# S5 output in four column groups, and a new order of gelu, exponentials, decay products and retained rows

**Profiler page.** One profiled execution on the slowest core, in us unless ns is written; L12 is line 12 of the kernel. 1 busy time (PEld: TensorE's weight loads), 2 busy tenths in 40 slices (PEclk: granted clock), 3 DMA queues, 4 the chain that ended last, 5 costly groups with the idle time before them and its releaser, 6 DMA issues.

```text
span 1461.4 us, 19738 instructions
## 1 busy us (share of the span) xinstructions
PE 1397.3 (96%) x7157; PEld 1180.5 (81%) x7157; DVE 1174.8 (80%) x1040; ACT 951.0 (65%) x839; POOL 157.8 (11%) x194
## 2 busy tenths in 40 slices
PE   7888999999998899999999999999999999999994
PEld 6777999998786788888878878888888887888883
DVE  5885687545585888888888888888898898889884
ACT  5543534345454677877877787787777777778772
POOL 4941446000310100000000000000000000000001
PEclk9999999999999999999999999999999999999998
DMA  7532677773644899999999999999999999999992
GB/s 283 181 82 92 207 252 253 238 261 132 174 127 154 306 396 395 334 396 393 348 387 396 382 352 394 395 334 394 396 341 391 394 377 354 395 392 343 394 378 103
DMA packets 201216, 449.07 MB, mean 307 GB/s; under 512 B 10224, under 2 KB 33232, under 8 KB 201008
## 3 DMA queue, kind: packets, MB, share of 16 engines
q1 hardware_dynamic: 198320, 441.24, 82.8%
q0 software_dynamic: 2848, 7.21, 2.0%
HBM read 427.85 MB, written 19.40 MB: 306 GB/s over the span
## 4 chain that ended last, share of the span: by engine, by line
PE 84%; DVE 6%; POOL 3%; DMA 3%; ACT 3%; issue 1%; SPq 0%; ACTq 0%; POOLq 0%; DVEq 0%
PE psum L1508 26%; PE psum L1510 26%; PE psum L1509 26%; PE psum L1826 2%; DVE wlo L1334 1%; DVE llo L1010 1%; ACT whi L936 1%; DMA par<-in_params 1%; DMA ringA<-in_ffn_w_gate 1%; DMA ringA<-in_ffn_w_down 1%; ACT L936 1%; PE psum L1497 0%; PE psum L1623 0%; PE psum L1797 0%; PE psum L1622 0%
## 5 line engine op out<-in xcount | busy, mean ns | idle before, releaser
L1334 DVE TENSOR_TENSOR wlo<-ringM,whi 128x2048 fp32r<-128x2048 f32 x240 | 547.6, 2292 | 87.5 <-ACT whi L936 87.5
L936 ACT ACTIVATE whi<-ringM 128x2048 fp32r<-128x2048 f32 x240 | 458.3, 1915 | 91.2 <-PE psum L1510 91.2
L1508 PE MATMUL psum<-whi,xgh 128*128 128x512 f32 x896 | 354.3, 395 | 6.6 <-DVE wlo L1334 6.6
L1510 PE MATMUL psum<-whi,xgl 128*128 128x512 f32 x896 | 349.4, 390 | 0.0
L1509 PE MATMUL psum<-wlo,xgh 128*128 128x512 f32 x896 | 348.7, 389 | 0.0
L1334 DVE TENSOR_TENSOR wlo<-ringA,whi 128x2048 fp32r<-128x2048 f32 x96 | 219.3, 2290 | 16.6 <-ACT whi L936 16.0
L1010 DVE TENSOR_TENSOR llo<-ringA,lhi 128x1024 fp32r<-128x1024 f32 x122 | 146.6, 1243 | 104.0 <-ACT lhi L788 103.6
L788 ACT ACTIVATE lhi<-ringA 128x1024 fp32r<-128x1024 f32 x122 | 122.6, 1055 | 154.5 <-PE psum L1510 111.8
L1508 PEld LDWEIGHTS psum<-whi,xgh 128*128 128x128 f32 x896 | 168.3, 188 | 42.6 <-DVE wlo L1334 9.5
L1510 PEld LDWEIGHTS psum<-whi,xgl 128*128 128x128 f32 x896 | 168.1, 188 | 35.8
L936 ACT ACTIVATE whi<-ringA 128x2048 fp32r<-128x2048 f32 x96 | 184.0, 1917 | 19.9 <-PE psum L1510 19.9
(11 more groups left out here) (278 smaller groups left out, 1719.8 us busy)
## 6 DMA issues: line engine op xcount, KB each, us to landing
ringM<-in_moe_w_up SPq DMA_DIRECT2D x96, 1024.0 KB, 9.2
ringM<-in_moe_w_down SPq DMA_DIRECT2D x80, 1024.0 KB, 8.2
ringM<-in_moe_w_gate SPq DMA_DIRECT2D x64, 1024.0 KB, 9.2
ringA<-in_moe_w_gate SPq DMA_DIRECT2D x48, 1024.0 KB, 8.1
ringA<-in_moe_w_down SPq DMA_DIRECT2D x32, 1024.0 KB, 8.9
ringA<-in_w_in SPq DMA_DIRECT2D x20, 1024.0 KB, 5.2
ringA<-in_moe_w_up SPq DMA_DIRECT2D x16, 1024.0 KB, 6.8
ringA<-in_ffn_w_gate SPq DMA_DIRECT2D x11, 1024.0 KB, 6.3
```

What stands on the lines that cost most here:

```text
L936: s.activation(whi[:, mt % RS, :], ringM[mt % RM], ACT.Copy).then_inc(whi_ready, 1)
L1334: v.tensor_tensor(wlo[:, mt % RS, :], ringM[mt % RM], whi[:, mt % RS, :].bitcast(F32), ALU.subtract).then_inc(wlo_ready, 1)
L1508: m(o, ah, bh, start=start, stop=False, skip_group_check=True)
L1510: return m(o, al, bh, start=False, stop=stop, skip_group_check=True)
```

**Old kernel.**

| what | value |
| --- | --- |
| time, median of 3 runs | 1466.76 us (1464.35 to 1471.39) |
| profiled execution, its time and span | 1463.18 us, 1461.4 us |
| busy share of the span | TensorE 96%, VectorE 80%, ScalarE 65%, GpSimd 11% |
| layer 0, S5 output matmuls with their fillers (TensorE) | 96.5 to 105.5 us |
| layer 1, the same | 418.1 to 427.2 us |
| layer 0, eight exps (L857), count product (L1164), reciprocal (L1170) start | 99.44, 102.35, 105.99 us |
| layer 1, count product, reciprocal start | 423.56, 427.20 us |
| layer 0 and layer 1, gelu (L861) starts | 105.70 and 427.33 us |
| layer 0 and layer 1, first matmul of the output projection | 120.69 and 442.31 us |
| 32 S5 kernel matmuls at four row offsets of a bank (L1561), layer 1 | 1.07 us on the chain |
| after 3.19 us of TensorE idle, 81.55 us: two 512-column matmuls (L1582) | 1.98 us; 80 to 93 us has a granted clock of 0.87 |
| two matmuls of the same form at 90.51 us (L1601) | 1.02 us |

**Reference program.**

```python
for layer in range(DEPTH):
    proj = rms_norm(h, norm1_g[layer]) @ w_in[layer]
    qa, ka, va, qr, kr, vr, gr, us = jnp.split(proj, cuts, axis=-1)
    ya = mixer_dilated(qa, ka, va, ...)      # p = exp(scores - m); o = (p / l) @ v
    yr = mixer_retention(qr, kr, vr, gr, ...)  # inner = (q @ k.T * decay) @ v, then a group norm
    yc = mixer_ssm(us, ...)
    h = h + jnp.concatenate([ya, yr, yc], axis=-1) @ w_out[layer]
    ...                                      # channel mixer

def mixer_ssm(...):
    ...                                      # states h_re, h_im by a scan
    y = C_re @ h_re - C_im @ h_im + d_skip * u
    z = jax.nn.gelu(y)                       # 256 tokens x 256 channels
    return z * jax.nn.sigmoid(z @ glu_w + glu_b)
```

**Change tried.** In the S5 output the operands change places: the chunk data is the stationary operand (32 columns), so four groups share a bank side by side on 32 partitions each, and the eight filler matmuls between the groups are gone. y then stands with the chunks on partitions; it goes to the scratch array in four transfers of 64 KB instead of eight of 32 KB, is read back with tokens on the partitions into `zk`, and TensorE turns it and ScalarE copies it to `zT`. On ScalarE the gelu stands ahead of the exps. On VectorE the decay products stand ahead of the wait for the exps, and `low_l` of tile 11 moves behind the row sums of the attention. On TensorE the retained rows stand ahead of the turned probabilities. In layer 0 the copy of `xsb` is made earlier, fourteen filler matmuls are gone, the swap of the states stands behind the attention scores, and twelve fillers follow it where eight did.

```diff
@@ -207,6 +207,7 @@
         xsb = take("xsb", GROUPS, NCH)
         t1 = take("t1", GROUPS, NCH)
         t2 = take("t2", GROUPS, NCH)
+        zk = xsb.rearrange("p a b -> p (a b)").rearrange("p (t n) -> p t n", t=2)
         G = take("G", GROUPS, NCH)
         Hs = take("Hs", GROUPS, NCH + 1)
         zT = take("zT", 2, CH, NCH)
@@ -255,6 +256,10 @@
         rt = take("rt", 320)
         row = take("row", 2 * NT, dtype=I32)
         assert top[0] <= ARENA, top[0]
+
+        y_rows = lambda j: scr_y.rearrange("(t k) (q j c) -> j k q t c", k=NCH, j=4, c=GC)[j]
+        y_part = lambda j: G[NCH * j:NCH * (j + 1), :, :].rearrange("p a b -> p (a b)").rearrange(
+            "p (q t c) -> p q t c", q=4, c=GC)
 
         def C(name, *shape):
             o, n = CO[name]
@@ -375,9 +380,8 @@
             def s5_rows_out(l):
 
                 sp.wait_ge(gelu_ready, l + 1)
-                for t in range(1, CH, 2):
-                    dst = scr_y.rearrange("(g c) (s k) -> s c g k", c=GC, k=NCH)[t]
-                    sp.dma_start(dst, G[GC * t:GC * (t + 1), :, :]).then_inc(y_out_sp, 16)
+                for j in range(1, 4, 2):
+                    sp.dma_start(y_rows(j), y_part(j)).then_inc(y_out_sp, 16)
 
             mixer_tiles(0)
             s5_rows_out(0)
@@ -706,13 +710,11 @@
                                    Kall[0:GC, :, 0:s + 1, :]).then_inc(toep_in, 16)
 
                 pool.wait_ge(gelu_ready, l + 1)
-                ysb = G
-                for t in range(0, CH, 2):
-                    dst = scr_y.rearrange("(g c) (s k) -> s c g k", c=GC, k=NCH)[t]
-                    pool.dma_start(dst, ysb[GC * t:GC * (t + 1), :, :]).then_inc(y_out, 16)
-                pool.wait_ge(y_out, 8 * CH * (l + 1))
-                pool.wait_ge(y_out_sp, 8 * CH * (l + 1))
-                pool.dma_start(zT.rearrange("p f s k -> p f (s k)"),
+                for j in range(0, 4, 2):
+                    pool.dma_start(y_rows(j), y_part(j)).then_inc(y_out, 16)
+                pool.wait_ge(y_out, 4 * CH * (l + 1))
+                pool.wait_ge(y_out_sp, 4 * CH * (l + 1))
+                pool.dma_start(zk,
                                scr_y.rearrange("(f p) n -> p f n", p=P)).then_inc(z_in, 16)
 
                 pool.wait_ge(var_ready, l + 1)
@@ -849,6 +851,9 @@
                     s.activation(qkT[:, 4 + 2 * q:6 + 2 * q, :].rearrange("p a b -> p (a b)"), PB[4 + q],
                                  ACT.Copy).then_inc(qkT_ready, 1)
 
+                act.wait_ge(y_ps, l + 1)
+                s.activation(G.rearrange("p a b -> p (a b)"), PB[7], ACT.Gelu_apprx_tanh).then_inc(gelu_ready, 1)
+
                 for t in range(NT):
                     for hh in range(HEADS):
                         if t == 0 and hh == 0:
@@ -857,13 +862,12 @@
                         s.activation(E[:, hh, c0:c1], E[:, hh, c0:c1], ACT.Exp,
                                      bias=st[:, 88 + 4 * t + hh:89 + 4 * t + hh]).then_inc(exp_ready, 1)
 
-                act.wait_ge(y_ps, l + 1)
-                s.activation(G.rearrange("p a b -> p (a b)"), PB[7], ACT.Gelu_apprx_tanh).then_inc(gelu_ready, 1)
-
                 for hh in range(HEADS):
                     act.wait_ge(pT_ps, 4 * l + hh + 1)
                     s.activation(PT[:, hh, :], PB[2 + hh % 2][:, 0:384], ACT.Copy).then_inc(PT_ready, 1)
 
+                act.wait_ge(zT_ps, l + 1)
+                s.activation(zT.rearrange("p f a b -> p (f a b)"), PB[3], ACT.Copy).then_inc(zT_ready, 1)
                 for j in range(2):
                     act.wait_ge(glu_ps, l + 1)
                     s.activation(sgm[:, j, :, :].rearrange("p a b -> p (a b)"), PB[6][:, 256 * j:256 * j + 256],
@@ -1077,6 +1081,10 @@
                 if l == 0:
                     low_l(BASE[l] + 8)
                     low_l(BASE[l] + 9)
+                flat = lambda w: w.rearrange("p a b -> p (a b)")
+                if l == 0:
+                    dve.wait_ge(x_ps, l + 1)
+                    v.tensor_copy(flat(xsb), PB[6]).then_inc(x_sb, 1)
                 dve.wait_ge(rq_ready, l + 1)
                 rs = st[:, 32:48].rearrange("p (t h) -> p t h", t=NT)
                 for t in range(NT):
@@ -1116,9 +1124,9 @@
                     low_l(BASE[l] + 6)
                     low_l(BASE[l] + 7)
 
-                flat = lambda w: w.rearrange("p a b -> p (a b)")
-                dve.wait_ge(x_ps, l + 1)
-                v.tensor_copy(flat(xsb), PB[6]).then_inc(x_sb, 1)
+                if l:
+                    dve.wait_ge(x_ps, l + 1)
+                    v.tensor_copy(flat(xsb), PB[6]).then_inc(x_sb, 1)
                 dve.wait_ge(x_sb, l + 1)
                 dve.wait_ge(rot_ready, l + 1)
                 lk.add(v.tensor_tensor(flat(t1), flat(xsb), flat(cosT), ALU.mult))
@@ -1129,8 +1137,8 @@
                 lk.wait()
                 lk.link(v.tensor_tensor(flat(t1), flat(t1), flat(t2), ALU.add))
                 if l:
-                    dve.wait_ge(y_out, 8 * CH * l)
-                    dve.wait_ge(y_out_sp, 8 * CH * l)
+                    dve.wait_ge(y_out, 4 * CH * l)
+                    dve.wait_ge(y_out_sp, 4 * CH * l)
                 v.tensor_tensor_scan(flat(G), flat(mg), flat(t1), 0.0, ALU.mult, ALU.add).then_inc(scan_ready, 1)
                 dve.wait_ge(scan_ready, l + 1)
                 if l:
@@ -1158,7 +1166,11 @@
                 lk.add(v.tensor_reduce(st[:, 84:88], E[:, :, 128:384], AX_X, ALU.max))
                 lk.wait()
                 v.tensor_scalar(st[:, 88:96], st[:, 80:88], -1.0, None, ALU.mult).then_inc(negm_ready, 1)
-                low_l(BASE[l] + 11)
+
+                for hh in range(HEADS):
+                    dve.wait_ge(rs_ps, 4 * l + hh + 1)
+                    v.tensor_tensor(AT[:, hh, :], PB[(4, 5, 0, 1)[hh]][:, 0:384], C("decay", 4, 384)[:, hh, :],
+                                    ALU.mult).then_inc(AT_ready, 1)
 
                 dve.wait_ge(exp_ready, 8 * (l + 1))
                 v.tensor_tensor(E, E, C("count").unsqueeze(1).to_broadcast([P, HEADS, 384]),
@@ -1168,11 +1180,7 @@
                 lk.add(v.tensor_reduce(st[:, 100:104], E[:, :, 128:384], AX_X, ALU.add))
                 lk.wait()
                 lk.link(v.reciprocal(st[:, 104:112], st[:, 96:104]))
-
-                for hh in range(HEADS):
-                    dve.wait_ge(rs_ps, 4 * l + hh + 1)
-                    v.tensor_tensor(AT[:, hh, :], PB[(4, 5, 0, 1)[hh]][:, 0:384], C("decay", 4, 384)[:, hh, :],
-                                    ALU.mult).then_inc(AT_ready, 1)
+                low_l(BASE[l] + 11)
 
                 mv = st[:, 48:64].rearrange("p (n c) -> p n c", c=2)
                 for t in range(NT):
@@ -1211,7 +1219,7 @@
                                     ALU.mult).then_inc(mixed_ready, 1)
 
                 dve.wait_ge(sgm_ready, 2 * (l + 1))
-                dve.wait_ge(z_in, 16 * (l + 1))
+                dve.wait_ge(zT_ready, l + 1)
                 steps = lambda w, j: w[:, 6 + j, :].rearrange("p (k s) -> p s k", s=CH)
                 for j in range(2):
                     lk.add(v.tensor_tensor(zT[:, j, :, :], zT[:, j, :, :], sgm[:, j, :, :], ALU.mult))
@@ -1574,9 +1582,6 @@
                     pe.wait_ge(proj_ready, PR + 4)
                     block_of(l, 3, 4, [0])
 
-                if l == 0:
-                    pe.wait_ge(proj_ready, PR + 6)
-                    keep_on(PB[2], 14)
                 pe.wait_ge(x_sb, l + 1)
                 pe.wait_ge(K_raw, 4 * l + 4)
                 m(PB[7], C("swap"), xsb.rearrange("p a b -> p (a b)"), start=True, stop=True).then_inc(perm_ps, 1)
@@ -1597,11 +1602,12 @@
                 turn_qk(QC + 256, 3)
                 if l:
                     block_of(l, 3, 4)
-                pe.wait_ge(scan_ready, l + 1)
-                m(PB[6], C("swap"), G.rearrange("p a b -> p (a b)"), start=True, stop=True).then_inc(perm_ps, 1)
-                if l == 0:
-                    keep_on(PB[7], 8)
-
+                def swap_states():
+                    pe.wait_ge(scan_ready, l + 1)
+                    m(PB[6], C("swap"), G.rearrange("p a b -> p (a b)"), start=True, stop=True).then_inc(perm_ps, 1)
+
+                if l:
+                    swap_states()
                 pe.wait_ge(proj_ready, PR + 12)
                 pe.wait_ge(qkT_ready, 4 * l + 2)
                 for hh in range(HEADS):
@@ -1609,19 +1615,26 @@
                     q_, k_ = qkT[lo:lo + 64, hh // 2, :], qkT[lo:lo + 64, 2 + hh // 2, :]
                     m(PB[hh][:, 0:128], q_[:, 0:128], k_[:, 0:128], start=True, stop=True)
                     m(PB[hh][:, 128:384], q_[:, 128:256], k_, start=True, stop=True).then_inc(s_ps, 1)
+                if l == 0:
+                    swap_states()
+                    keep_on(PB[7], 12)
                 pe.wait_ge(qr_ready, 4 * (l + 1))
                 turn_qk(QR, 4)
                 turn_qk(KR, 5)
 
                 pe.wait_ge(toep_in, 16 * CH * (l + 1))
                 pe.wait_ge(hs_ready, l + 1)
```

(43 more changed lines are left out.)

**After the run.** The edit cost 1.4% of the run time.

| | before | after |
| --- | --- | --- |
| median time | 1465.9 us | 1486.3 us (1484.7 to 1487.7) |
| ratio to before, 95% interval | | 1.0143 (1.012 to 1.0166) |
| span of the profiled execution | 1461.4 us | 1485.8 us |
| granted clock, mean | 0.99 | 0.976 |

The kernel became 1.4% slower. The two traces can be laid beside each other at five points: the start, the masking of the scores (`E<-psum`) and the first matmul of the output projection in each layer, and the end.

What follows compares the result with a forecast made beforehand. Between a mixer's projections VectorE and y's round trip through HBM set the pace, not TensorE. 1466.8 us, plus 11.5 for later output projections, plus 2 for the clock, gave 1480 us, range 1466 to 1488 us.

Steps and rivals of the forecast that it cites:

- The mechanism: Between a mixer's two projections: late `low_l` of tile 11 delays tile 13, y's stores and read back; projections together 11.5 us later.
- The cause: VectorE and SyncE: `low_l` of tile 11 ends about 108.7 us in layer 0, not 101.7; tile 13 precedes the y stores.
- The queue: SyncE's queue: the y stores wait behind the tile; tile 4.9 us, stores about 1.9 us, read back 3.0 us.
- The chain up to `low_l`: VectorE: count product to reciprocal 3.8 us, `low_l` 2.35 us, ending about 108.7 us in layer 0, 431.3 in layer 1.
- The gelu: ScalarE, layer 0: gelu at about 98 us, 7 us earlier; exps behind it and another table load end near 102.6 us.
- the clock: TensorE idles some 7 us awaiting y, so its clock falls: 1 us or so added a layer.
- the turning and copy: After the read back of y, ahead of the gate matmul: about 1.1 us.
- from the gate matmuls on: From the gate matmul to the output projection: 6.3 us.
- The gain that was looked for on the other side: VectorE: each layer gains its idle waits, 1 to 2 us, if y's stores aren't held up; 1463 us.
- The S5 outputs: TensorE: S5 outputs shrink from 9.0 us to 2 to 3 us.

**Why the prediction was right, and where it was off.**

The forecast was 1480 us, slower, with a range of 1466 to 1488 us; 1486.3 us was measured. The mechanism was the one forecast. Its size was too small: from the masking of the scores to the output projection the two layers together lost 17.8 us where 13.5 us were forecast, and about 6.6 us more lie outside of these stretches in the traces, where the forecast had nothing.

- The cause, as forecast: the change moves the `low_l` of tile 11 behind the row sums of the attention. SyncE may not issue tile 13 before that `low_l` is done, and its two stores of y stand behind tile 13 in its list. In the trace after, that `low_l` ends at 111.3 us in layer 0, where it had ended at 101.7 us; SyncE's stores go out at 111.8 us, though y was ready at 100.9 us, and TensorE then idles 9.3 us. This is the main cause of the slower time, and it is shown from both sides: with the stores alone put ahead of that tile the changed kernel took 1463.8 us, and the old kernel with nothing but that `low_l` moved late took 1483.0 us.
- The queue, as forecast: small stores behind a 1 MB tile do not pass it. Taken as 4.9 us for the tile and 1.9 us for the stores, it was 7.2 us from the end of `low_l` to the read back, not 6.8. That the sum comes so close is in part luck. The stores of the new layout took 3.5 us with no tile ahead of them, not 1.9 us, but issued 0.4 us behind the tile they landed only 1.4 us after it, at 118.0 us.
- The chain up to `low_l` was 0.8 us too short in layer 0: from the masks to its end 13.3 us were reckoned, 14.1 were measured (in layer 1 14.7 and 14.8). TensorE was not the reason, since it began the S5 outputs 1.0 us after the masks and had them done by 100.2 us. ScalarE had no idle time from 97.88 us on: its copies of the turned rows (to 98.97 us), a table load of 1.28 us, the gelu, another table load of 1.28 us and the exps stand one behind the other. The gelu was put at 2.6 us after the masks and began 3.0 us after them, and from its start until VectorE went on behind the exps it was 4.8 us, not 4.5.
- The step that failed in size was the clock. About 1 us a layer was added for it, for an idle time of some 7 us; TensorE idled 9.3 us. The trace has 1.12 us for the turning where it takes 0.61 us at the full clock, and 3.78 us for the gate matmuls where they had taken 1.95 us: 2.3 us a layer in these two alone. On the way to the output projection the turning and copy took 1.8 us where 1.1 were reckoned (1.3 at the full clock), and from the gate matmuls on it was 7.8 us, not 6.3. With 36 filler matmuls in the wait the changed kernel took 1481.9 us, 4.4 us less. From the masks to the output projection the forecast comes to 31.5 us in layer 0 (25.3 before, 5.2 and 1 more), and 34.1 us were measured.
- The gain that was looked for on the other side came out as forecast: VectorE's idle waits were put at 1 to 2 us a layer and a time of 1463 us if the stores were not held up. With the stores put first the stretch from the masks to the output projection was 1.3 us shorter than before in layer 0 and 1.5 us in layer 1, and the kernel took 1463.8 us. The S5 outputs shrank from 9.0 to 2.0 us, within the 2 to 3 us forecast, but the exps now run behind the gelu and a second table load, and VectorE waits 2 us for them.
- Not in the forecast were 1.8 us at the start of the trace, 1.5 us between the layers' two stretches and 3.3 us after them. The 1.8 us go with the load of `par`: with the stores put first, and all else of the change in place, it took 9.73 us, and the masks began at 95.51 us, 0.1 us later than before. Of the 3.3 us up to 1.7 us can be the clock (an estimate: 4 us at 0.57 instead of 1.00). It was still 0.57 from 463 to 467 us, in the first matmuls of layer 1's output projection; before it was 1.00 there (443 to 447 us). No run was made for the rest, which is no larger than what these stretches vary by: in the six traces of this case the one between lasts 295.9 to 300.1 us and the one after 1019.1 to 1022.6 us.

**What to carry to other kernels.**

Before an operation is moved on one engine, ask which other engine's list it gates: a buffer that comes free later delays a load, and whatever stands behind that load in the same in-order list, however small and however long ready. A latency-bound store belongs ahead of a prefetch that nobody needs yet. A stage shortened by 7 us on TensorE was worth 1.3 to 1.5 us a layer here, since VectorE and not TensorE set the pace.

**What the runs showed of the hardware that was not expected.**

The clock can fall behind fillers too. In the run with fillers TensorE had 8.45 us of dense matmuls in layer 0, then idled 1.78 us, turned y in 0.66 us and idled 0.69 us; the clock then fell under the gate matmuls, which took 3.68 us. In layer 1, behind the same 8.45 us of fillers, the idle time was 0.81 us instead of 1.78 us, and the same matmuls took 1.99 us. The windows of that run show it:

```profile
119.00:122.00 3.00, 1.22 (x7) 0.61 (x5) 0.78 (x2) 0.00 (x0) 1.96 (x3) 1.00 0.33 87
122.00:124.00 2.00, 1.31 (x4) 1.05 (x4) 0.51 (x1) 1.86 (x2) 0.00 (x0) 0.71 0.00 0
124.00:126.00 2.00, 2.00 (x6) 1.55 (x6) 0.00 (x0) 0.02 (x1) 0.00 (x0) 0.50 0.01 4
...
453.00:457.00 4.00, 3.06 (x20) 2.56 (x19) 1.31 (x4) 3.22 (x8) 0.00 (x0) 1.00 0.00 0
```

The clock was still full when the turning began at 121.4 us and at its lower level from 124 us on, while TensorE was busy. So a busy TensorE did not keep the clock up here, and fillers that stop short of the wait's end may be lost. The two layers of one trace show this; no run changed the idle time alone.
